# Choosing 256 of up to 1,024 keys by bisecting a threshold with counts, in place of repeated top-eight passes

## What was changed

The rounds are replaced by a search for the 256th largest value of each row. The sign of that value is found by counting the non-negative scores; the row is multiplied by the sign. Then a power of two is found in eight counts, and 23 fraction bits in 23 more: each count is one pass over the row that compares with a threshold held per partition and accumulates the number of hits, followed by two operations on one element per partition that set the next threshold. Three row tiles take turns, step by step: (2, 3, 4), then (5, 6, 7). `choose` makes the mask: one more count, a scan that numbers the elements equal to the threshold, and five other passes over the row. The passes write to two scratch rows, which are the gating group's `mixed` tiles up to the first mix and its `vn` tile after the second. The credit given between quarters is larger, no work of this kind is left between attention units, and what is not done when the plan of the projections ends is done before the first attention unit (`drain`). The tile `iw` and its neighbours are laid out anew, with the middle area rounded up to 512 bytes.

```diff
--- before.py
+++ after.py
@@ -2523,49 +2523,159 @@
             yield
-class TopK:
+KEY_GROUPS = ((2, 3, 4), (5, 6, 7))
+EXPONENTS = tuple(2.0 ** n for n in (64, 32, 16, 8, 4, 2, 1))
+FRACTION, LEAST = 23, 2.0 ** -126
+class Bisected:
     def __init__(self, K):
-        self.K, self.steps = K, self.run()
-        self.cost = [2 * (t + 1) * P / 960 + 0.2 for t in range(2, ST) for _ in range(TOPK // 8 + 1)]
-        self.credit = 0.0
+        self.K, self.at, self.held, self.turn = K, {}, {}, 0
+        self.scored, self.credit, self.scratch = ST, 0.0, None
+        self.steps = self.run()
+        self.due = next(self.steps, None)
+    def mark(self, i, instruction):
+        self.K.vs.mark(instruction)
+        self.at[i] = self.K.vs.n
+    def ready(self, i):
+        self.K.v.wait_ge(self.K.vs.sem, self.at[i])
+    def count(self, i, t, threshold, op=ALU.is_ge):
+        k, b = self.K.kth[i], self.turn % 2
+        self.turn += 1
+        if b in self.held:
+            self.K.v.wait_ge(self.K.vs.sem, self.held[b])
+        self.mark(i, self.K.v.tensor_scalar(self.scratch[b][:, 0:(t + 1) * P], self.K.sel[t], threshold, 0.0, op, ALU.add, accum_out=k.n))
+        self.held[b] = self.at[i]
+    def powers(self):
+        v, vs, pw = self.K.v, self.K.vs, self.K.halves
+        vs.mark(v.memset(pw[:, 0:1], 0.5))
+        n = 1
+        while n < FRACTION + 1:
+            m = min(n, FRACTION + 1 - n)
+            v.wait_ge(vs.sem, vs.n)
+            vs.mark(v.tensor_scalar(pw[:, n:n + m], pw[:, 0:m], 0.5 ** n, None, ALU.mult))
+            n += m
     def run(self):
         K = self.K
         v, S, vs = K.v, K.S, K.vs
-        for t, view in K.sel.items():
-            v.wait_ge(S["sel"], t - 1)
-            for i in range(TOPK // 8):
-                top = K.tops[i % 2]
-                vs.mark(v.max(top, view))
-                v.wait_ge(vs.sem, vs.n)
-                vs.mark(v.match_replace(view, top, view, TAKEN))
-                v.wait_ge(vs.sem, vs.n)
-                yield
-            v.tensor_scalar(view, view, TAKEN, MASKED, ALU.not_equal, ALU.mult).then_inc(S["chosen"], 1)
-            K.chosen[t] = t
-            yield
-
-    def step(self):
-        next(self.steps, None)
-        if self.cost:
-            self.cost.pop(0)
-
-    def pump(self, us, scored):
+        yield (KEY_GROUPS[0][-1], 2.0)
+        self.powers()
+        for group in KEY_GROUPS:
+            slots = list(enumerate(group))
+            weigh = lambda t: (group[-1], (t + 1) * P / 960 + 0.4)
+            v.wait_ge(S["sel"], group[-1] - 1)
+            for i, t in slots:
+                yield weigh(t)
+                self.count(i, t, 0.0)
+            yield (group[-1], 1.5)
+            for i, t in slots:
+                k = K.kth[i]
+                self.ready(i)
+                self.mark(i, v.tensor_scalar(k.u, k.n, float(TOPK), None, ALU.is_ge))
+            for i, t in slots:
+                k, w = K.kth[i], (t + 1) * P
+                self.ready(i)
+                vs.mark(v.tensor_scalar(k.sign, k.u, 2.0, -1.0, ALU.mult, ALU.add))
+                self.mark(i, v.tensor_scalar(k.rank, k.u, 2.0 * TOPK - 1 - w, w - TOPK + 1.0, ALU.mult, ALU.add))
+            for i, t in slots:
+                self.ready(i)
+                self.mark(i, v.tensor_scalar(K.sel[t], K.sel[t], K.kth[i].sign, None, ALU.mult))
+            for n, f in enumerate(EXPONENTS + (None,)):
+                for i, t in slots:
+                    yield weigh(t)
+                    self.ready(i)
+                    self.count(i, t, K.kth[i].bound if n else 1.0)
+                for i, t in slots:
+                    k = K.kth[i]
+                    self.ready(i)
+                    self.mark(i, v.tensor_scalar(k.u, k.n, k.rank, f - 1.0 / f if f else 0.5, ALU.is_ge, ALU.mult))
+                for i, t in slots:
+                    k = K.kth[i]
+                    self.ready(i)
+                    if n == 0:
+                        self.mark(i, v.tensor_scalar(k.bound, k.u, 1.0 / f, None, ALU.add))
+                    else:
+                        self.mark(i, v.scalar_tensor_tensor(k.bound, k.u, 1.0 / f if f else 0.5, k.bound, ALU.add, ALU.mult))
+            for i, t in slots:
+                k = K.kth[i]
+                self.ready(i)
+                self.mark(i, v.scalar_tensor_tensor(k.power, k.bound, LEAST, k.bound, ALU.is_ge, ALU.mult))
+            for i, t in slots:
+                k = K.kth[i]
+                self.ready(i)
+                vs.mark(v.tensor_scalar(k.steps, K.halves, k.power, None, ALU.mult))
+                self.mark(i, v.tensor_scalar(k.bound, k.power, 1.5, None, ALU.mult))
+            for n in range(FRACTION):
+                for i, t in slots:
+                    yield weigh(t)
+                    self.ready(i)
+                    self.count(i, t, K.kth[i].bound)
+                for i, t in slots:
+                    k = K.kth[i]
+                    self.ready(i)
+                    self.mark(i, v.tensor_scalar(k.u, k.n, k.rank, -0.5 if n < FRACTION - 1 else -1.0, ALU.is_ge, ALU.add))
+                for i, t in slots:
+                    k = K.kth[i]
+                    self.ready(i)
+                    self.mark(i, v.scalar_tensor_tensor(k.bound, k.u, k.steps[:, n:n + 1], k.bound, ALU.mult, ALU.add))
+            for i, t in slots:
+                yield (group[-1], 8.0 * (t + 1) / ST)
+                self.choose(i, t)
+    def choose(self, i, t):
+        K = self.K
+        v, S, k, x = K.v, K.S, K.kth[i], K.sel[t]
+        other, order = (buffer[:, 0:(t + 1) * P] for buffer in self.scratch)
+        vs = K.vs
+        v.wait_ge(vs.sem, vs.n)
+        vs.mark(v.tensor_scalar(k.bound, k.bound, k.sign, None, ALU.mult))
+        self.mark(i, v.tensor_scalar(x, x, k.sign, None, ALU.mult))
+        self.ready(i)
+        self.count(i, t, k.bound, ALU.is_gt)
+        self.ready(i)
+        vs.mark(v.tensor_scalar(k.left, k.n, -1.0, float(TOPK), ALU.mult, ALU.add))
+        self.mark(i, v.tensor_scalar(other, x, k.bound, MASKED, ALU.is_le, ALU.mult))
+        self.ready(i)
+        self.mark(i, v.tensor_scalar(x, x, k.bound, None, ALU.is_equal))
+        self.ready(i)
+        self.mark(i, v.tensor_tensor_scan(order, x, x, 0.0, ALU.add, ALU.max))
+        self.ready(i)
+        self.mark(i, v.scalar_tensor_tensor(x, order, k.left, x, ALU.is_le, ALU.mult))
+        self.ready(i)
+        v.scalar_tensor_tensor(x, x, -MASKED, other, ALU.mult, ALU.add).then_inc(S["chosen"], 1)
+        v.wait_ge(S["chosen"], t - 1)
+    def pump(self, us):
         self.credit += us
-        while self.cost and self.credit >= self.cost[0] and ST - 1 - (len(self.cost) - 1) // (TOPK // 8 + 1) <= scored:
-            self.credit -= self.cost[0]
-            self.step()
+        while self.scratch and self.due and self.due[0] <= self.scored and self.credit >= self.due[1]:
+            self.credit -= self.due[1]
+            self.due = next(self.steps, None)
         self.credit = min(self.credit, 4.0)
+    def drain(self):
+        while self.due:
+            self.due = next(self.steps, None)
 def dve_two(K, top):
     v, S, vs, m = K.v, K.S, K.vs, K.t2
     for x in range(FIRST2, 2 * FIRST2):
         dve_half(K, x)
-    norm, scored = iter(()), 0
+    norm = iter(())
+    top.scored, top.scratch = 0, m.mixed
     for event in PLAN2:
         if event[0] == "q":
             x, part = event[1:]
@@ -2575,7 +2685,7 @@
                     v.memset(m.wsT[HD:P, :, 0:HD], 0.0).then_inc(S["sgu_ws"], 1)
                     norm = sgu_norm(K)
             next(norm, None)
-            top.pump(1.9 if scored < ST - 1 else 2.3, scored)
+            top.pump(2.2 if top.scored < ST - 1 else 2.9)
         elif event[0] == "s":
             n = event[1]
             t, h = IDX_UNITS[n]
@@ -2584,7 +2694,6 @@
             if n == 0:
                 v.wait_ge(S["p1_read"], misc2(K, ("iw",)) + 1)
             v.wait_ge(S["ix_relu"], n + 1)
-            top.credit -= 0.4
             if h == 0:
                 v.tensor_scalar(sel, r, wcol, None, ALU.mult).then_inc(S["ix_add"], 1)
             else:
@@ -2593,7 +2702,7 @@
             if h == IDX_HEADS - 1:
                 v.wait_ge(S["ix_add"], n + 1)
                 v.memset(sel[0:HD, width - HD:width], MASKED).then_inc(S["sel"], 1)
-                scored = t
+                top.scored = t
         elif event[0] == "mix":
             kk = event[1]
             for _ in norm:
@@ -2602,6 +2711,8 @@
                 v.wait_ge(*K.loads[("sgu_bs", kk, r)])
             v.wait_ge(S["p1_turned"], misc2(K, event) + 1)
             y = m.mixed[kk]
+            v.wait_ge(vs.sem, vs.n)
+            top.scratch = [m.vn[:, 4 * i:4 * i + 4].rearrange("p s n -> p (s n)") for i in range(2)] if kk else None
             v.tensor_tensor(y.rearrange("p (n s) -> p n s", s=P), K.pair[3].rearrange("p (n s) -> p n s", s=P), over(m.bs[:, kk], 1, ST), ALU.add).then_inc(S["p1_read"], 1)
```

(21 more changed lines are left out.)

## The computation

```python
def dsa_attention(q, k, v, iq, ik, iw, t5_table):
    k_sel = min(TOPK_MAX, seq // 4)          # 256
    ...
        logits = jnp.einsum('bqhd,bsd->bqhs', iqb, ikf) * (IDX_DIM ** -0.5)
        score = jnp.einsum('bqhs,bqh->bqs', jax.nn.relu(logits), iwb * (IDX_HEADS ** -0.5))
        score = jnp.where(admissible[None], score, -jnp.inf)
        _, idx = lax.top_k(score, k_sel)
        kg = jax.vmap(lambda kk, ii: kk[ii])(k, idx)
        vg = jax.vmap(lambda vv, ii: vv[ii])(v, idx)
        s = jnp.einsum('bqhd,bqkhd->bqhk', qb, kg) * (dh ** -0.5)
        s = s + t5_bias
        p = softmax_f32(s, v.dtype)
        return jnp.einsum('bqhk,bqkhd->bqhd', p, vg)
```

## Baseline

| what | value |
|---|---|
| median of 3 runs | 3232.5 us (3231.4 to 3242.53) |
| the profiled execution's own time | 3240.52 us |
| its span in the profile | 3238.7 us |
| PE busy | 3051.9 us (94%) |
| DVE busy | 2092.4 us (65%) |
| ACT busy | 1178.4 us (36%) |
| POOL busy | 517.3 us (16%) |
| mean granted clock | 0.974 |

### One profiled run, no edit

How to read it: one execution, slowest core, us unless ns; L and a number is a source line. 1 busy time by engine, 2 the same in 40 slices (tenths; PEclk the granted TensorE clock), 3 DMA queues, 4 the chain that set the end, 5 groups by cost and what they waited for, 6 DMA issues and landing times. The chain is left out here.

```text
span 3238.7 us, 38198 instructions
## 1 busy us (share of the span) xinstructions
PE 3051.9 (94%) x14528; PEld 2429.3 (75%) x14528; DVE 2092.4 (65%) x3086; ACT 1178.4 (36%) x2199; POOL 517.3 (16%) x537
## 2 busy tenths in 40 slices
PE   7999998998899999899998879999879999999999
PEld 6787876776788888677886657745568788888887
DVE  6111744698889937739998796889876444444444
ACT  2211331577677833234234765101462211111110
POOL 1000003454111101221343243010001000000000
PEclk9999999999999999999998979999889999999999
DMA  6323125544644344241374332321001111111111
GB/s 244 140 79 108 52 76 178 168 137 145 190 105 105 118 169 173 84 103 40 118 218 146 94 135 72 116 67 56 33 11 65 53 52 46 46 52 52 53 39 65
DMA packets 190769, 324.05 MB, mean 100 GB/s; under 512 B 16435, under 2 KB 113875, under 8 KB 190587
## 3 DMA queue, kind: packets, MB, share of 16 engines
q1 hardware_dynamic: 169722, 248.72, 24.9%
q0 software_dynamic: 20864, 72.89, 6.2%
HBM read 232.14 MB, written 88.11 MB: 99 GB/s over the span
## 5 line engine op out<-in xcount | busy, mean ns | idle before, releaser
L216 PE MATMUL banks<-b3mlpw_part,b3mlp_acthi 128*128 128x512 f32 x1024 | 315.2, 389 | 0.0
L216 PE MATMUL banks<-b3h4a_hi,b3mlpw_part 128*128 128x512 f32 x960 | 298.0, 389 | 2.2 <-DVE b3mlpw_part L3729 2.2
L428 PE MATMUL banks<-b1ln_w,b_hThi 128*128 128x512 f32 x768 | 239.8, 394 | 3.3 <-DVE b_hTlo L335 3.3
L3774 DVE TENSOR_TENSOR b3out_x<-b3out_x,banks 128x1024 f32<-128x1024 f32 x128 | 154.8, 1219 | 111.6 <-PE banks L216 111.6
L216 PEld LDWEIGHTS banks<-b3mlpw_part,b3mlp_acthi 128*128 128x128 f32 x1024 | 192.3, 188 | 40.0
L216 PEld LDWEIGHTS banks<-b3h4a_hi,b3mlpw_part 128*128 128x128 f32 x960 | 179.9, 187 | 43.1 <-DVE b3mlpw_part L3729 2.6
L3745 ACT ACTIVATE b3mlp_relu<-banks 128x1024 f32<-128x1024 f32 x32 | 32.9, 1027 | 492.6 <-PE banks L216 492.6
L530 PE MATMUL banks<-b_hThi,b1item_hi 128*128 128x512 f32 x464 | 196.2, 423 | 3.4 <-DVE b1item_lo L519 3.1
L216 PE MATMUL banks<-b3mlpw_part,b3mlp_actlo 128*128 128x512 f32 x512 | 199.2, 389 | 0.0
L3763 DVE TENSOR_TENSOR b3mlp_relu<-b3mlp_relu 128x1024 f32<-128x1024 f32 x32 | 39.2, 1225 | 238.8 <-ACT b3mlp_relu L3745 238.8
L216 PE MATMUL banks<-b3out_lo,b3mlpw_part 128*128 128x512 f32 x480 | 189.5, 395 | 0.0
(11 more groups left out here) (462 smaller groups left out, 6966.2 us busy)
## 6 DMA issues: line engine op xcount, KB each, us to landing
qk_spill<-b1scan_qk SPq DMA_DIRECT2D x64, 256.0 KB, 3.0
b1att_k<-qk_spill SPq DMA_DIRECT2D x64, 256.0 KB, 7.5
b1out_ws<-in_w_out SPq DMA_DIRECT2D x16, 1024.0 KB, 5.0
b3mlpw_stage<-in_w_mlp_down SPq DMA_DIRECT2D x16, 1024.0 KB, 4.8
b2h_stage<-in_w_in SPq DMA_DIRECT2D x30, 512.0 KB, 5.1
b3mlpw_stage<-in_w_mlp_up SPq DMA_DIRECT2D x15, 1024.0 KB, 5.2
b1item_stage<-in_w_in SPq DMA_DIRECT2D x29, 512.0 KB, 4.3
b1ln_stage<-in_w_in SPq DMA_DIRECT2D x12, 1024.0 KB, 5.2
```

The costliest lines, as they stand in the source:

```text
L216: last = pe.matmul(out, x, y, start=i == 0, stop=i == n - 1)
L428: last = pe.matmul(K.bank[n % 6], a, b, start=part + k + c == 0, stop=part + k + c == 6)
L3774: v.tensor_tensor(K.m4.x3[:, st], K.m4.x3[:, st], pair, ALU.add).then_inc(S["ml_acc"], 1)
```

## Timing with the edit

Slower: a run takes 0.77% more time than it did.

The kernel after takes 3256.36 us (median of 4 runs, 3255.28 to 3259.02) against 3231.95 us before, a ratio of 1.0077 with a 95% interval of 1.0063 to 1.0091: 24 us slower. The profiled spans are 3257.2 and 3238.7 us.

A forecast was written before the change was run, and what follows sets the result against it. TensorE and VectorE were taken to limit in turn, TensorE in the projections. Added to the time before, +3 us at the index scores, +32 of delay and -30 in the attention, about +5, gave 3238 us, range 3205 to 3268.

The forecast's parts named there:

- three outcomes: Whole kernel against before: faster by over 0.5% (chance 0.28), within 0.5% (0.33), slower by over 0.5% (0.39).
- the hole: End of the projections: search left over ends near 1776 us and holds the attention back by about 32 us.
- the attention's gain: Attention stretch: with VectorE free of rounds, PE idles less and 30 us come back; the memory stage's loads keep most time.
- the other outcome, without a hole: End of the projections: counts shrink by some 60 us, no drain is left, and the kernel takes about 3203 us.
- The price of the search: VectorE: 32 steps 200 to 240 us, masks 36, start 8; about 264 us against 360 before.
- The scoring stretch: Projections before the last index scores: about 26 us of search fit there and cost TensorE some 3 us.
- The way to the other side: Search counts: if one runs like the plain TENSOR_SCALAR (694 ns for 1,024), the kernel takes about 3203 us.

## Afterwards

### Why the prediction came out right, and which of its terms were off

The main cause of the 24 us: the search is placed so that it must be finished before the first attention unit, and VectorE has 57 us more of it than fits beside the projections. PE idles through them (1.43 us busy of 57). The attention without any search or rounds between its units gives back 36 us, not enough. With the last stretch of the same search between the attention units, as the old rounds had stood, and the new memory layout kept, the kernel took 3205.1 us, 0.991 of the kernel before; with all old rounds that the projections leave over put ahead of the attention it took 3329.4 us in one run. So the place costs 51 us with the search (3256.4 against 3205.1) and 97 us with the rounds (3329.4 against 3232.8), and the search by itself is worth 27 us to the kernel at the old place and 73 us at the new one.

- **Forecast 3238 us in a range of 3205 to 3268, with slower as the likeliest of three outcomes; measured 3256.** The sum was +3 us at the index scores, +32 us of hole, -30 us in the attention. In the profiled spans it came out as +4, +57 and -36 us; what lies ahead of the projections and behind the attention was 6 us shorter in this pair of profiles, and the medians differ by 24 us. The outcome was the forecast one, but it owes something to luck: the hole was 25 us too short in the sum, and the attention's gain, 6 us too small, hid a part of that. The forecast also put the other outcome, without a hole, at 3203 us; its own terms of +3 and -30 us give 3206.
- **The price of the search: 264 us of VectorE against 360, read from one element a cycle for the accumulating pass.** The rounds' own instructions had kept VectorE busy for 357 us and the search's did for 290 (VectorE's busy time as a whole fell by 60 us). Of the 290 about 34 us are waits for GpSimd: 21 us at the one-element update of the fraction steps (138 * (369 - 214) ns), 3 us at that of the exponent steps, and 10 us at the wide passes of the sign and the mask, added up from records that last over 0.5 us longer than their length explains. Without them it is 256 us, 8 less than priced. The passes themselves were priced nearly right: a count over 1,024 keys, put at 1.1 us, kept VectorE for 1.20 us (its record lasts 1276 ns and overlaps the next), and a step of both groups, put at 6.3 to 7.5 us, took 6.7 us where nothing waited (2.75 for the narrow tiles, 3.95 for the wide ones).
- **The hole: 32 us forecast, 57 measured. This is the term that failed.** The forecast had 238 us of search run from 1538 us without a wait; the search there took 259 us, and some 4 us of other work and idle time lay between. It left out that VectorE and GpSimd get in each other's way. GpSimd splits the next weights and rows during the projections, in pairs of 2.4 us subtractions every 10.9 us, and the search's operations with two inputs in SBUF that met them, however small, waited until they were over. MAX8 and MATCH_REPLACE8 of the old rounds never did (at most 1224 and 1211 ns for the widest row, with means of 1222 and 1209). Written with one tensor input, the small updates no longer waited (282 ns at most, 2442 in the kernel after) and the kernel took 3247.0 us instead of 3256.4. That form costs about 54 ns more each, which ate 9.7 us of the 24 that were won, and waits of other operations grew by some 5 us. The Trainium skill, "SBUF — State Buffer", section "Who interferes with whom", says that a VectorE instruction with two SBUF inputs contends with a GpSimd instruction that reads SBUF, that a plain `tensor_scalar` can contend too, and that the form which writes out its accumulator does not. The trace agrees on all three: 2442 ns for two one-element inputs, 2828 ns for a plain pass over 896 elements, and no count above 1286 ns. The 34 us of waits are more than the 25 us by which the term was short, as the search without them was 8 us cheaper than priced.
- **The scoring stretch: 3 us forecast, 4 measured** (the projections last 411.8 us from first to last matmul, 407.9 before). It was argued from VectorE's load at the index scores; the waits show one 8.0 us wait of PE's weight loads for the gating mix where there was one of 1.5 us, while the longest wait at the index scores fell from 4.8 to 2.0 us. So it lies at the mix, not at the scores.
- **The attention: 30 us back forecast, 36 measured.** Its PE busy time fell from 208 to 194 us and its idle time from 49 to 28. Cut at the last gate of each stage, the granted clock was 0.91, 0.97 and 0.96, where it had been 0.91, 0.87 and 0.86: PE waited less between its bursts and was granted more of its full 2.4 GHz. The forecast took it that the memory stage, the middle one, would keep most of its time for its loads. It did not: it fell from 66 to 54 us at a DMA share of 0.73 (0.59 before), beside 10 and 14 us in the first and the last stage. With 13 fraction steps in place of 23, and so no hole ahead of it, the attention took 222 us, so loads that landed in the hole are not the reason.
- **The way to the other side, a count at the speed of the plain pass, did not come.** A count over 1,024 keys took 1276 ns, near the 1222 ns of MAX8 and not the 694 ns of the plain TENSOR_SCALAR.
- **Not forecast: what makes most of the search run ahead of the attention is the credit of 2.9 us a quarter, and only the last two masks stand there by the final drain.** With the drain alone taken out the attention still started 44 us after the last projection matmul (61 us with it), the two masks, 16 us of VectorE, stood ahead of the last stage instead, and the kernel took 3260.0 us. A quarter of the projections lasts 2.8 us on PE. A credit above that, on an engine that waits for nothing there, is a promise to be late.

### What to carry to other kernels

Work that shares an engine with a critical stage should fill the slack of both stages around it: 66 us of search by the program's own costs, placed between attention units, cost the attention 11 us, where the search put wholly ahead of it held it back by 57. Before such work is moved into one stage, sum its real durations against that stage's length, waits for other engines included. And where GpSimd streams through SBUF, look at VectorE's smallest instructions too: here the number of their tensor inputs decided whether they waited, not their size.

### What was not expected of the hardware

- A VectorE instruction over one element per partition took up to 2442 ns while GpSimd ran a 2.4 us subtraction, and two GpSimd subtractions in a row held up one group of three such instructions twice, by 3.0 us together (3.44 us against 0.48).
- The waits go both ways: GpSimd's subtraction took 2712 ns, with a median of 2396, where a plain TENSOR_SCALAR over 768 elements had started first, and 3319 ns, with a median of 2394, where a SCALAR_TENSOR_TENSOR over 1,024 elements had.
- A one-element TENSOR_SCALAR with both scalars read from SBUF took 268 ns, one with a single such scalar 205, and SCALAR_TENSOR_TENSOR in the same place 214.
- The scan took 2292 ns for 1,024 elements, 2.2 ns for each, where a count took 1.2 and a plain TENSOR_SCALAR 0.7.
